# Rotated q of the second half turned by transposing transfers instead of by TensorE and ScalarE

### What does this kernel compute?

```python
h = rms_norm(x, pre_norm_g[l])
p = h @ w_in[l] + b_in[l]                                 # (B, S, IN_COLS)
q, k, v, g_attn, glu_val, glu_gate, g_conv = jnp.split(p, SPLIT_POINTS, axis=-1)
q = partial_rope(q.reshape(B, S, N_HEADS, HEAD_DIM), cos, sin)
k = partial_rope(k.reshape(B, S, N_KV_HEADS, HEAD_DIM), cos, sin)
v = v.reshape(B, S, N_KV_HEADS, HEAD_DIM)
attn = sliding_window_attention(q, k, v, sinks[l]) * jax.nn.silu(g_attn)
conv = conformer_conv(glu_val, glu_gate, w_dw[l], b_dw[l], conv_ln_g[l], conv_ln_b[l],
                      w_pw[l], b_pw[l]) * jax.nn.silu(g_conv)
y = jnp.concatenate([attn, conv], axis=-1) @ w_out[l] + b_out[l]
x = x + rms_norm(y, post_norm_g[l])
```

### What does the change do?

The second half's q tiles are turned by the function that turned those of the first half: 16 transposing transfers on the SyncE queue, each issued when VectorE has written the tile. The second half gets four q buffers instead of two. The turns on TensorE, the ScalarE copies and their two semaphores are gone; VectorE waits for a buffer's transfer to land before it writes the buffer again, and the scores wait for the tile's transfer.

```diff
@@ -227,7 +227,7 @@
         kvf = [at([256], F32) for _ in range(3)]
         kb2 = [at([2, 2, 64], BF16) for _ in range(3)]
         at0, at1 = Bump(at.p, O_AT), Bump(at.p, O_AT)
-        qb = [[a([512], BF16) for _ in range(n)] for a, n in ((at0, 4), (at1, 2))]
+        qb = [[a([512], BF16) for _ in range(n)] for a, n in ((at0, 4), (at1, 4))]
         rt1 = [[a([8, 2, 8], F32) for _ in range(2)] for a in (at0, at1)]
         rt2 = [[a([8, 2, 8], F32) for _ in range(2)] for a in (at0, at1)]
         rk1 = [[a([2, 2, 8], F32) for _ in range(2)] for a in (at0, at1)]
...
@@ -387,15 +387,6 @@
                         mm = e.matmul(out=bank[b], lhsT=XT[s][:, k, c0:c0 + 128], rhs=WBUF[1][:, k, :],
                                       start=(k == 0), stop=(k == 15))
                 mm.then_inc(m_q, 1)
-
-            def q_turn(n):
-
-                b = next_bank("qt", n, a_qt, n + 1)
-                e.wait_ge(v_qb, 8 + n + 1)
-                for t in range(4):
-                    mm = e.transpose(out=bank_bf[b][:, t * 128:(t + 1) * 128],
-                                     in_=qb[1][n % 2][:, t * 128:(t + 1) * 128], identity=ident)
-                mm.then_inc(m_qt, 1)
 
             def first_half_qkv():
                 e.wait_ge(v_one, 1)
...
@@ -467,21 +458,15 @@
                 e.wait_ge(l_wq[1], 32)
                 for j in range(1, 9):
                     q_tile(1, 0, j, next_bank("q", 15 + j, v_qf, 16 + j))
-                    if j > 1:
-                        q_turn(j - 2)
                 for j in range(1, 9):
                     kv_tile(1, j, 8 + j, next_bank("kv", 8 + j, v_kf, 9 + j))
-                    if j == 1:
-                        q_turn(7)
-                    else:
+                    if j > 1:
                         k_turn(7 + j, (j - 2) % 3, next_bank("kt", 7 + j, a_kt, 8 + j))
                 e.wait_ge(l_wb[1], 96)
                 for j in range(1, 9):
                     q_tile(1, 1, j, next_bank("q", 23 + j, v_qf, 24 + j))
                     if j == 1:
                         k_turn(16, 7 % 3, next_bank("kt", 16, a_kt, 17))
-                    else:
-                        q_turn(8 + j - 2)
 
             def attention_gates(s):
                 for c in range(8):
...
@@ -494,8 +479,6 @@
                             mm = e.matmul(out=bank[b], lhsT=WBUF[c // 4][:, k, (c % 4) * 128:(c % 4 + 1) * 128],
                                           rhs=XT[s][:, k, c0:c0 + 512], start=(k == 0), stop=(k == 15))
                         mm.then_inc(m_ga, 1)
-                        if s == 1 and c == 0 and t2 == 0:
-                            q_turn(15)
 
             def glu_group(s, c, gi):
                 st, h0, n = GRP[s][gi]
...
@@ -533,10 +516,7 @@
                 g, j = units[u]
                 if u == 0:
                     e.wait_ge(a_kt, (9, 17)[s])
-                if s == 0:
-                    e.wait_ge(l_q[j % 4], 16 * ((8 * g + j - 1) // 4 + 1))
-                else:
-                    e.wait_ge(a_qt, u + 1)
+                e.wait_ge(l_q[j % 4], 16 * ((16 * s + u) // 4 + 1))
                 for t in range(4):
                     for eh in range(2):
                         b = 4 + 2 * eh + t // 2
...
@@ -710,12 +690,6 @@
                 e.copy(out=kT[:, :, j * 128:(j + 1) * 128],
                        in_=bank_bf[bank_of["kt", i]][:, 0:256].rearrange("p (g n) -> p g n", n=128)).then_inc(a_kt, 1)
 
-            def q_copy(n):
-                g, j = units[n]
-                e.wait_ge(m_qt, n + 1)
-                e.copy(out=MIX[:, 4 * g:4 * g + 4, (j - 1) * 128:j * 128],
-                       in_=bank_bf[bank_of["qt", n]][:, 0:512].rearrange("p (t n) -> p t n", n=128)).then_inc(a_qt, 1)
-
             def first_half_qkv():
                 def step(name, n):
                     if name == "SQ":
...
@@ -741,20 +715,14 @@
                         step(name, n)
 
             def second_half_qkv():
-                for n in range(7):
-                    q_copy(n)
                 e.wait_ge(g_kvt, 2)
                 e.wait_ge(v_xn, 17)
                 e.copy(out=kT[:, :, 0:128], in_=kvt[:, 0:2, :])
                 for j in range(1, 9):
                     k_pass(8 + j, (j - 1) % 3)
-                    if j == 1:
-                        q_copy(7)
-                    else:
+                    if j > 1:
                         k_copy(7 + j, j - 1)
                 k_copy(16, 8)
-                for n in range(8, 15):
-                    q_copy(n)
 
             def attention_gates(s):
                 for c in range(8):
...
@@ -768,8 +736,6 @@
                         e.wait_ge(m_ga, i + 1)
                         e.activation(out=GA[:, c, t2 * 512:(t2 + 1) * 512], in_=bank[bank_of["ga", i]], func=AF.Silu,
                                      bias=cp(C_BGA + c, C_BGA + c + 1)).then_inc(a_ga, 1)
-                        if s == 1 and c == 0 and t2 == 0:
-                            q_copy(15)
 
             def exps(s, u, part):
                 w, st, eu = 16 * s + u, ast[u % 3], eb[u % 2]
...
@@ -958,10 +924,7 @@
                 a1, a2 = rt1[s][m % 2], rt2[s][m % 2]
                 e.tensor_tensor(out=a1, in0=u, in1=cos, op=ALU.mult)._wait_ge(v_qf, m + 1).then_inc(v_qm, 1)
                 e.tensor_tensor(out=a2, in0=u, in1=sin, op=ALU.mult).then_inc(v_qm, 1)
-                if s == 0:
-                    e.wait_ge(l_q[j % 4], 16 * (m // 4))
-                elif m >= 18:
-                    e.wait_ge(m_qt, m - 17)
+                e.wait_ge(l_q[j % 4], 16 * (m // 4))
                 e.tensor_tensor(out=dst[:, :, 0:8], in0=a1[:, :, 0, :], in1=a2[:, :, 1, :],
                                 op=ALU.subtract)._wait_ge(v_qm, 2 * (m - 8) + 2)
                 e.tensor_tensor(out=dst[:, :, 8:16], in0=a1[:, :, 1, :], in1=a2[:, :, 0, :], op=ALU.add)
...
@@ -1101,9 +1064,9 @@
                 _, h0, n = GRP[s][gi]
                 i = 24 * s + 3 * c + gi
                 w = 8 * s + c
-                if w == 0 and gi == 0:
+                if c == 0 and gi == 0:
                     for k in range(4):
-                        e.wait_ge(l_q[k], 64)
+                        e.wait_ge(l_q[k], 64 * (s + 1))
                 if w >= 2 and gi == 0:
                     e.wait_ge(l_scr[c % 2], 16 * (w // 2))
                 e.scalar_tensor_tensor(out=hglu[c % 2][:, h0:h0 + n], in0=ub[i % 2][:, 0:n], scalar=1.0, in1=vb[i % 2][:, 0:n],
...
@@ -1379,7 +1342,7 @@
             def q_turn(m, j, ready, value):
                 e.wait_ge(ready, value)
                 g = m // 8 % 2
-                e.dma_start(out=MIX[:, 4 * g:4 * g + 4, (j - 1) * 128:j * 128], in_=qb[0][m % 4],
+                e.dma_start(out=MIX[:, 4 * g:4 * g + 4, (j - 1) * 128:j * 128], in_=qb[m // 16][m % 4],
                             transpose=True).then_inc(l_q[j % 4], 16)
 
             def first_half_qkv():
...
@@ -1409,6 +1372,8 @@
             def second_half_qkv():
                 e.wait_ge(v_y, 32)
                 e.dma_start(out=bkv[1], in_=bqkv_d[:, 1024:1280]).then_inc(l_bkv, 16)
+                for m in range(16, 32):
+                    q_turn(m, m % 8 + 1, v_qb, m - 7)
 
             def weights_turn(s, u):
                 w = 16 * s + u
```

More of the change, by code:

```diff
@@ L292, in build_program @@
         l_outq = [sem("l_outq%d" % i) for i in range(4)]
-        m_gb, m_xt, m_kv, m_kt, m_q, m_qt = [sem("m_" + n) for n in ("gb", "xt", "kv", "kt", "q", "qt")]
+        m_gb, m_xt, m_kv, m_kt, m_q = [sem("m_" + n) for n in ("gb", "xt", "kv", "kt", "q")]
         m_ga, m_val, m_gate, m_cv, m_s, m_o = [sem("m_" + n) for n in ("ga", "val", "gate", "cv", "s", "o")]
         m_gc, m_st, m_pw, m_y = [sem("m_" + n) for n in ("gc", "st", "pw", "y")]
-        a_ss, a_rms, a_xt, a_sin, a_kp, a_kt, a_qt = [sem("a_" + n) for n in ("ss", "rms", "xt", "sin", "kp", "kt", "qt")]
+        a_ss, a_rms, a_xt, a_sin, a_kp, a_kt = [sem("a_" + n) for n in ("ss", "rms", "xt", "sin", "kp", "kt")]
         a_ga, a_val, a_tanh, a_ex, a_sink, a_cv, a_sq = [sem("a_" + n) for n in ("ga", "val", "tanh", "ex", "sink", "cv", "sq")]
```

### What does the profiler show before the change?

The page is one execution under the profiler, slowest core; times in us unless marked ns, Lnnn a source line. Parts: engine busy times, 40 slices in busy tenths (PEclk is TensorE's granted clock), DMA queues, the critical chain, the costliest instruction groups (busy, mean ns, idle before and its releaser), DMA issues.

```text
span 1053.3 us, 17882 instructions; the slowest of 8 cores (1039.7 to 1053.3 us)
## 1 busy us (share of the span) xinstructions
PE 1006.6 (96%) x6682; PEld 533.0 (51%) x6682; DVE 540.2 (51%) x921; ACT 383.4 (36%) x999; POOL 219.0 (21%) x216
## 2 busy tenths in 40 slices
PE   4999999999998999999999999999999999999996
PEld 2785445555554444445444744455555544444443
DVE  5475203667677294266535640046786729433334
ACT  4440113554554362055311212255554635302112
POOL 1170000344455200000000000013554450000000
PEclk9999999999999999999999999999999999999999
DMA  8998645699999979978499413386889976994434
GB/s 221 239 165 122 100 80 84 148 181 179 208 162 191 187 148 159 213 200 201 97 149 174 83 21 70 70 192 152 173 183 198 216 157 160 179 168 69 74 70 108
DMA packets 68405, 156.73 MB, mean 149 GB/s; under 512 B 45681, under 2 KB 46065, under 8 KB 57969
## 3 DMA queue, kind: packets, MB, share of 16 engines
q0 software_dynamic: 8928, 80.74, 45.2%
q1 hardware_dynamic: 59394, 74.85, 29.2%
HBM read 188.99 MB, written 36.83 MB: 214 GB/s over the span
## 4 chain that ended last, share of the span: by engine, by line
PE 70%; DMA 11%; issue 6%; DVE 5%; POOL 4%; ACT 3%; SPq 0%; DVEq 0%; ACTq 0%; POOLq 0%
PE psum L662 18%; PE psum L582 11%; PE psum L494 10%; PE psum L511 5%; PE psum L387 5%; PE psum L516 5%; DMA arena<-arena 4%; DMA arena<-x_ext 4%; PE psum L633 3%; DMA arena<-w_out 3%; PE psum L528 2%; PE psum L366 2%; PE psum L447 2%; PE psum L384 2%; POOL arena L1282 2%
## 5 line engine op out<-in xcount | busy, mean ns | idle before, releaser
L662 PE MATMUL psum<-arena 128*128 128x512 bf16 x1024 | 222.6, 379 | 0.0
L662 PEld LDWEIGHTS psum<-arena 128*128 128x128 bf16 x1024 | 99.9, 98 | 118.9
L511 PE MATMUL psum<-arena 128*128 128x352 bf16 (+1 forms) x768 | 121.0, 311 | 0.0
L516 PE MATMUL psum<-arena 128*128 128x352 bf16 (+1 forms) x768 | 120.7, 310 | 0.0
L582 PE MATMUL psum<-arena 128*128 128x512 bf16 x512 | 113.2, 383 | 0.0
L494 PE MATMUL psum<-arena 128*128 128x512 bf16 x512 | 111.0, 379 | 0.0
L781 ACT ACTIVATE arena<-psum,arena 128x128 f32<-128x128 f32 x256 | 91.1, 380 | 34.4 <-DVE arena L1062 34.3
L1054 DVE COPY_PREDICATED psum<-arena,psum 128x1024 f32<-128x1024 uint16 x32 | 38.7, 1209 | 109.8 <-PE psum L545 109.8
L516 PEld LDWEIGHTS psum<-arena 128*128 128x128 bf16 x768 | 75.2, 98 | 37.7
L511 PEld LDWEIGHTS psum<-arena 128*128 128x128 bf16 x768 | 72.5, 98 | 41.4 <-issue 6.7
L1282 POOL TENSOR_TENSOR arena<-arena 128x1024 bf16<-128x1024 f32 x32 | 60.9, 1903 | 123.2 <-DVE arena L1070 123.2
(11 more groups left out here) (132 smaller groups left out, 1253.1 us busy)
## 6 DMA issues: line engine op xcount, KB each, us to landing
arena<-w_in POOLq DMA_DIRECT2D x12, 2048.0 KB, 16.5
arena<-x_ext SPq DMA_DIRECT2D x18, 1024.0 KB, 11.5
arena<-w_in POOLq DMA_DIRECT2D x15, 1024.0 KB, 11.1
out<-arena POOLq DMA_DIRECT2D x15, 1024.0 KB, 8.0
arena<-w_out POOLq DMA_DIRECT2D x6, 2048.0 KB, 21.4
scr<-arena SPq DMA_DIRECT2D x16, 264.0 KB, 4.4
arena<-scr SPq DMA_DIRECT2D x16, 264.0 KB, 3.9
arena<-scr SPq DMA_DIRECT2D x16, 263.8 KB, 4.8
```

Source lines behind the costliest of these rows:

```text
L511: mm = e.matmul(out=bank[bv][:, 0:n], lhsT=wbuf[:, k, o:o + 128], rhs=XT[s][:, k, st:st + n], start=(k == 0), stop=(k == 15))
L516: mm = e.matmul(out=bank[bg][:, 0:n], lhsT=wbuf[:, k, o + 128:o + 256], rhs=XT[s][:, k, st:st + n], start=(k == 0), stop=(k == 15))
L662: mm = e.matmul(out=bank[b], lhsT=MIX[:, k, j * 128:(j + 1) * 128], rhs=rhs[:, k, :], start=(k == 0), stop=(k == 15))
```

### How fast was the old version?

| what | value |
|---|---|
| time, median of 3 runs | 1056.24 us (1052.81 to 1058.79) |
| profiled execution, its own time | 1054.94 us |
| its span (slowest core, core 6) | 1053.3 us |
| spans of the other cores | 1039.7 to 1049.7 us |
| TensorE matmuls busy | 1006.6 us, 96% of the span |
| VectorE busy | 540.2 us, 51% |
| ScalarE busy | 383.4 us, 36% |
| DMA engines' busy share, 530 to 553 us, 553 to 582 us, 582 to 605 us, 605 to 684 us | all of it, 0.89, 0.48, 0.27 |
| 16 transposing transfers of the first half, issue to landing, min/median/max | 2.4/7.3/18.4 us |
| second half, first matmul of a k and v tile (core 6) | 581.87 us |
| second half, first scores (core 6) | 682.12 us |

### What happened to the run time?

The kernel now needs 5.8% more time.

The changed kernel takes 1116.11 us, the median of four executions (1114.93 to 1118.9 us). The ratio to the kernel before is 1.0582, with a 95% interval of 1.0558 to 1.0607: about 60 us are lost, where 4.9 us were to be taken off TensorE. The profiled execution took 1114.93 us; its slowest core is core 5, with a span of 1113.4 us.

A forecast was written before the change was run, and what follows sets the result against it. TensorE was taken to bound the kernel where the change acts; 4 us of load delay less 2.2 us saved gave about +2 us, near 1057.5 us, with a range from 1051.5 to 1064 us.

The forecast's parts named there:

- 2.2 us saved: Behind the k and v weights' load: 0.4 us and eight turns at 0.22 us still gained, some 2.2 us.
- The sum taken off TensorE: Second half's q turns: fourteen at 0.22 us (3.1 us), the first 1.4 us, one among k and v tiles 0.4 us; 4.9 us.
- the 2.7 us forecast for that part: Before the first k and v tile: TensorE would come there 2.7 us earlier and wait for the weights' load.
- The place of the wait: At the first k and v tile (581.87 us): TensorE, coming 2.7 us earlier, would wait for weights landing at 581.7 us.
- the delay of that load, put at 4 us: K and v weights' load: four transposing transfers ahead delay it up to 5 us, three on it 1 us; likeliest 4 us.
- The slower way that the prediction named: Transfers landing after 18 us hold VectorE's q buffers; TensorE waits at k turns, another 6 us, some 1064 us; slower: chance 0.25.

### Why was the prediction wrong?

The prediction forecast 1057.5 us, within half a per cent of before; measured were 1116.11 us. (Its own sum, 4 us of delay less 2.2 us saved, gives 1058.0 us on top of 1056.24 us; nothing hangs on the half microsecond.)

**The sum taken off TensorE was right.** 4.9 us were forecast and 4.3 us are left over when the waits and the clock are taken off: the first eight q tiles end 27.8 us after their start instead of 30.5 us, the 2.7 us forecast for that part. With only the last eight tiles turned by transfers, the stretch from the first q tile to the first scores was at least 1.6 us shorter on every core.

**The place of the wait was right.** The forecast was that the k and v weights bind: they had landed at 581.7 us for tiles that began at 581.87 us, and TensorE would come earlier and wait. It did wait there, on every core, though the weights had had slack on some cores before (on core 5 they landed at 563.6 us for tiles at 568.3 us).

**The step that failed is the delay of that load, put at 4 us.** It was worked out by adding occupation: 1.3 us of all sixteen DMA engines for each transposing transfer, measured in a stretch where most of the six had no load beside them. Beside the transfers the load of the k and v weights took 60.5 us on the slowest core, where it had taken 12.9 us, and the next load 64.8 us, where it had taken 15.8 us; the transposing transfers held VectorE's buffers until they landed, 14 to 20 us apart, where one alone lands 2.4 us after its issue. This mutual slowing is the main cause of the 60 us: TensorE waited 46.4 us for the weights and 15.4 us for VectorE. (Another 13 us of the slowest core's growth lie behind this stretch, at a lower granted clock, and are not explained; a core without them ends 53.5 us later than the slowest did before.) The occupation alone was not put too low: eight transfers by themselves, kept apart from the loads, took 43.2% of the DMA engines' time over 12 us, 0.65 us each. Four runs show that the meeting with the loads is the cause. With the first eight transfers kept apart by waits from the two loads (and so from the output stores ahead of them), and all sixteen still there, the kernel took 1056.2 us. With only the last eight tiles turned by transfers, where no weights are awaited, it took 1052.6 us. With only the second load held back it took 1081.4 us, and TensorE waited 26.6 us. With the same transfers made plain (q stays unturned, so the kernel leaves out the turn) it took 1068.9 us: the loads landed in 11 to 15 us and a packet of a transfer took 0.019 us, where a transposing one beside the loads took 0.49 us. What the transposing does inside the engines, the packets' times don't tell; that stays open. So does whether the transfers must begin beside the output stores for it, which no run separates.

**The slower way that the prediction named did come on top, and its size was far off.** It was that transfers landing after the full 18 us of the slowest in the first half hold VectorE and the k turns, another 6 us. VectorE was held for 69 us in all (core 5) and TensorE waited 15.4 us at the first k turn, behind 46.4 us for the weights. 18 us was the slowest landing of the first half, and was taken as a bound. It was a sign that a transfer beside a load does not move at its own pace. These are the first half's transfers beside one load, on core 6 of the kernel before:

```profile
L1382 SPq DMA_TRANSPOSE arena<-arena x4: 1194/2854/5623, 62.7 to 76.3; - x4
...
DMA to landing us min/median/max: 6.2/13.2/18.4
```

The four transfers issued there from 62.7 to 76.3 us took 18.4, 14.9, 11.6 and 6.2 us, so all landed at 81 to 82.5 us, right behind the load beside them (issued at 62.6 us, landed 18.0 us later). The transfer issued at 82.3 us, beside the next load (82.2 to 98.5 us), again landed when that load had, at 99.0 us. Read as one event, that said that the transfers wait for the load; a median of 7.3 us hid it. It did not say that the load would be slowed, for there it was not.

The Trainium skill, in "DMA: Bandwidth & Descriptors", section "Issuing engines are not separate DMA queues", says that transfers from every engine run on the same 16 DMA engines and interleave; the traces agree, the plain transfers landing after up to 30.9 us beside the stores and loads and 2.2 us without. In "Advanced Engine Details and Errata", section "X-Bar Transpose (TRN2)", it says: "TRN2 transpose DMAs are as fast as regular DMAs". Alone the traces agree (2.4 us against 2.2 us for the same tile); beside the loads they don't (0.49 us against 0.019 us a packet), and there the measurement decides.

### What carries over to other kernels?

Before moving work from a compute engine to transfers, list what is in flight on the DMA engines where each transfer would stand, and which of those transfers the bounding engine awaits; as here, a transfer's price measured alone needn't hold beside others, and they may pay too. Transposing transfers were free in a quiet stretch (eight tiles, 1.7 us saved) and cost some 60 us beside two weight loads, the first of which TensorE awaits. When several landings of different lengths end at one moment, take it as one wait, not as a spread of latencies.

### What did the runs show of the hardware?

- Transposing transfers and weight loads slowed each other in the second half: 35 to 69 GB/s with the DMA engines 8 or 9 tenths occupied, where the kernel before moved 178 GB/s (560 to 581 us).
- It isn't so everywhere: in the first half a 2 MB load beside four transposing transfers landed in 18.0 us, no slower than others, and only the transfers waited. There the load was issued first; in the second half the transfers came first and the output stores were still in flight. Which of the two matters is open. Wherever a load went just ahead of a transfer it kept its time, and the transfer landed right behind it: issued at 674.4 and 675.9 us on core 5 of the changed kernel, they took 16.8 and 15.9 us, and at 621.7 and 623.1 us on core 6 of the kernel with only the last eight turned by transfers, 15.4 and 14.4 us.
- The loss differs between cores: the stretch grew most on cores that reached it first (to 199.0 us on core 1, start at 538.3 us) and least on one that came late (150.3 us on core 2, start at 546.8 us), but core 7, early at 539.6 us, took 161.6 us. The two loads took 18.9 and 21.9 us on core 2 and 67.5 and 72.3 us on core 1, though on both the transfers came first. So that order alone doesn't give the loss either; what sets its size is open.
- The granted clock fell while TensorE waited (0.53 in 46 us of waiting) and was back at 1.00 from 637 us; the tiles at the lower clock cost 3.3 us, small beside the waits. Its two levels are 1.2 and 2.4 GHz, so 0.53 is near the lower.
